# Storing each group's gates in four quarters over four tiles in a hybrid decoder step

### What does this kernel compute?

```python
def block_fn(xb):                                  # PEER, 128 tokens
    ...
    idx = jnp.take_along_axis(cand_idx, pos, axis=-1)
    gate = jax.nn.softmax(best, axis=-1)
    u = expert_u[idx]
    act = jax.nn.gelu(jnp.einsum('thkd,td->thk', u, xb).astype(jnp.float32), approximate=False)
    vv = expert_v[idx]
    return jnp.einsum('thk,thkd->td', (gate * act).astype(xb.dtype), vv)
```

### What was edited?

The store of a group, until now one transfer of 2 MB when the group's last unit is copied, becomes four transfers of 32 of the 128 experts each (512 KB). They are started after the tile in which the group ends and after each of the next three. A group's semaphore now counts four transfers, and both places that wait for it wait for all four.

```diff
+GSTORES = 4
...
                     if part == 0:
                         for n in range(2):
-                            sp.wait_ge(g_stored[n], 16 * ((GROUPS + 1 - n) // 2))
+                            sp.wait_ge(g_stored[n], 16 * GSTORES * ((GROUPS + 1 - n) // 2))
                     load_g(0, part)
...
                 if g >= 2 and col == 0:
-                    act.wait_ge(g_stored[g % 2], 16 * (g // 2))
+                    act.wait_ge(g_stored[g % 2], 16 * GSTORES * (g // 2))
                 nc.scalar.activation(G_st[g % 2][:, :, col:col + UNIT], bank(4 + n % 4).rearrange("p (q k) -> p k q", q=UNIT),
                                      ACT.Copy).then_inc(g_used, 1)
-                if n % UPG == UPG - 1:
-                    act.wait_ge(g_used, n + 1)
-                    act.dma_start(G_dram[g], G_st[g % 2][:, :, :]).then_inc(g_stored[g % 2], 16)
+
+            def store_gates(g, part):
+
+                of = slice(part * CHUNKS // GSTORES, (part + 1) * CHUNKS // GSTORES)
+                act.wait_ge(g_used, UPG * (g + 1))
+                act.dma_start(G_dram[g][:, of, :], G_st[g % 2][:, of, :]).then_inc(g_stored[g % 2], 16)
...
                 if two is not None:
                     keep_unit(2 * two + 1)
+                g, part = divmod(c - U1 - (SPAN - 2), SPAN)
+                if 0 <= g < GROUPS and part < GSTORES:
+                    store_gates(g, part)
```

### What did one profiled run look like?

One profiled execution on the slowest core, in us unless ns is written; L12 is line 12 of the kernel. 1 busy time (PEld: TensorE's weight loads), 2 busy tenths in 40 slices (PEclk: granted clock), 3 DMA queues, 4 the chain that ended last, 5 costly groups with the idle time before them and its releaser, 6 DMA issues.

```text
span 2071.6 us, 33162 instructions
## 1 busy us (share of the span) xinstructions
PE 2020.1 (98%) x12589; PEld 1882.1 (91%) x12589; DVE 1429.7 (69%) x2384; ACT 864.7 (42%) x1409; POOL 924.8 (45%) x541
## 2 busy tenths in 40 slices
PE   7999999999999999999999999999999999999998
PEld 7998799999999999999999999999988888888886
DVE  4403844343313369999997888876788888888886
ACT  4322421222233344455556766765333333333333
POOL 4432422343434333377775654654534444444440
PEclk9999999999999999999999999999999999999999
DMA  4220045422223322366779999999999999999994
GB/s 158 92 82 31 21 143 204 170 95 86 87 82 135 112 72 72 97 213 220 233 251 359 339 349 356 353 326 379 401 368 372 376 381 395 378 378 378 380 378 164
DMA packets 168126, 490.09 MB, mean 237 GB/s; under 512 B 17656, under 2 KB 58872, under 8 KB 166200
## 3 DMA queue, kind: packets, MB, share of 16 engines
q1 hardware_dynamic: 101176, 269.10, 36.3%
q0 software_dynamic: 46080, 167.79, 22.1%
q10 hardware_dynamic: 20736, 51.39, 6.3%
HBM read 426.11 MB, written 62.11 MB: 236 GB/s over the span
## 4 chain that ended last, share of the span: by engine, by line
PE 65%; DVE 19%; DMA 11%; POOL 2%; issue 1%; ACT 0%; DVEq 0%; ACTq 0%; POOLq 0%
PE pair L680 32%; PE pair L1004 26%; DMA erow<-in_urows,row_idx 8%; DVE erow L1856 4%; DMA erow<-in_urows,x_idx 3%; DVE o2a L1869 3%; DVE w_lo L1862 2%; DVE eq L1812 2%; POOL erow L651 2%; PE pair L854 1%; DVE eq L1810 1%; DVE pos L1783 1%; PE pair L897 1%; PE pair L788 1%; PE pair L760 1%
## 5 line engine op out<-in xcount | busy, mean ns | idle before, releaser
L591 POOL TENSOR_TENSOR w_lo<-w_raw,w_hi 128x1024 fp32r<-128x1024 f32 x160 | 404.3, 2534 | 528.5 <-ACT w_hi L1054 528.3
L968 PE MATMUL pair<-h_hi,w_hi 128*128 128x384 f32 x1024 | 357.8, 349 | 6.5 <-DVE w_lo L1862 4.2
L968 PE MATMUL pair<-h_lo,w_hi 128*128 128x384 f32 x1024 | 347.9, 340 | 0.0
L968 PE MATMUL pair<-h_hi,w_lo 128*128 128x384 f32 x1024 | 347.5, 339 | 0.0
L1054 ACT ACTIVATE w_hi<-w_raw 128x1024 fp32r<-128x1024 f32 x243 | 256.2, 1055 | 192.1 <-PE pair L680 118.7
L1004 PE MATMUL pair<-w_hi,p_hi 128*128 128x512 f32 x768 | 303.3, 395 | 2.5 <-DVE p_lo L1912 2.5
L1862 DVE TENSOR_TENSOR w_lo<-w_raw,w_hi 128x1024 fp32r<-128x1024 f32 x208 | 254.5, 1224 | 70.5 <-ACT w_hi L1362 64.4
L1004 PE MATMUL pair<-w_hi,p_lo 128*128 128x512 f32 x768 | 303.0, 395 | 0.0
L1004 PE MATMUL pair<-w_lo,p_hi 128*128 128x512 f32 x768 | 303.0, 395 | 0.0
L651 POOL DMA_INDIRECT erow<-in_urows,row_idx x128 | 220.7, 1724 | 180.2 <-DVE row_act L1856 160.7
L651 POOL DMA_INDIRECT erow<-in_vrows,row_idx x128 | 180.2, 1407 | 245.2 <-DVE y_tok L1899 229.2
(11 more groups left out here) (352 smaller groups left out, 3541.4 us busy)
## 6 DMA issues: line engine op xcount, KB each, us to landing
w_raw<-in_wtiles SPq DMA_DIRECT2D x368, 512.0 KB, 5.6
a_scratch<-a_ring ACTq DMA_DIRECT2D x128, 192.0 KB, 5.2
g_scratch<-g_st ACTq DMA_DIRECT2D x12, 2048.0 KB, 13.4
pg<-g_scratch SPq DMA_DIRECT2D x64, 384.0 KB, 9.3
pa<-a_scratch SPq DMA_DIRECT2D x64, 384.0 KB, 5.6
c_ring<-in_c0T SPq DMA_DIRECT2D x32, 256.0 KB, 2.8
o_cs<-cn_ring SPq DMA_DIRECT2D x32, 256.0 KB, 2.0
x_in<-in_x SPq DMA_DIRECT2D x8, 272.0 KB, 5.3
```

Source lines behind the costliest of these rows:

```text
L591: nc.gpsimd.tensor_tensor(w_lo[r % RING][:, :, :], w_raw[r % RING][:, :, :], w_hi[r % RING][:, :, :].bitcast(F32), ALU.subtract).then_inc( ...
L968: mm = nc.tensor.matmul(out[:, 0:ND], w[r][:, k, :], flat(x_part)[:, k, 0:ND], start=(k == 0 and w is w_hi and x_part is H_hi), stop=(k == ...
```

### How long did it take before?

| what | value |
|---|---|
| median of 3 runs | 2067.82 us (2066.64 to 2074.22) |
| profiled execution: its own time, its span | 2073.28 us, 2071.6 us |
| TensorE matmul busy | 2020.1 us, 98% |
| VectorE, ScalarE, GpSimd busy | 69%, 42%, 45% |
| mean granted clock | 0.993 |
| DMA, 1090 to 1470 us | 355 GB/s |

### What happened to the run time?

New time over old: 0.9924, so faster.

The kernel takes 2053.94 us (median of 4 runs, 2051.7 to 2055.35) against 2068.27 us before (the three runs above and a fourth): a ratio of 0.9924, 95% interval 0.9906 to 0.9943, or 14.3 us. The profiled executions, 2054.55 us after and 2073.28 us before, lie further apart than the medians, since that of before is 5 us above its median. What follows is an account of those two, whose spans differ by 18.8 us.

A forecast was written before the change was run, and what follows sets the result against it. The prediction took TensorE to set the time, held up once a group by late gathered rows. From 2068 us it took off 16 for late rows and added 4 for slipped weight loads: 2056 us, range 2045 to 2071 us.

The forecast's parts named there:

- Late rows hold up TensorE once a group: Group stretch: a row gathered beside a 2 MB store takes about 14 us, and TensorE stands 1.6 us before the gate unit.
- at most 21 us to give: Eleven periods of 30.1 us against the quickest of 28.2 us: late rows and clock drops cost at most about 21 us.
- three quarters of it come: Group stretch: of the 21 us at most that late rows cost, about 16 us are taken as won.
- Spreading works because a row competes with a quarter of the store at a time: Group stretch: with 512 KB beside each of four tiles, a row should land in well under 14 us.
- The ring of four row buffers: Gathered rows: four buffers, about nine rows used in a period, tolerate a row of some 9 to 12 us by estimate.
- Three more issues a group: ScalarE in the group stretch: the added store issues cost it about 1 us, which it has spare.
- The late last quarter: After the last group: it lands some 5 us later than the 2 MB store, weight loads slip as much; 4 us charged.
- The sum: Whole kernel: 2068 minus 16 won in the groups plus 4 charged at the end, 2056 us.

### Why was the prediction right?

The main cause: before the change, while a group's store of 2 MB in pieces of 16 KB lasted, the rows that GpSimd gathers came late, VectorE waited up to 6.5 us for one, and the one-hots that it makes next reached TensorE late by way of ScalarE. In the eleven periods between the first and the last group's end TensorE stood idle for 13.3 us and lost another 5 us by estimate to the lower clock behind the longest gaps. That stretch took 331.2 us and takes 311.2 us now, with TensorE always busy. Two properties of the change each bring this about, or nearly, without the other. With one whole store a group laid out in pieces of 4 KB instead of 16 KB the stretch took 312.9 us; with four stores over four tiles whose pieces stayed at 16 KB it took 311.2 us. The totals of these two were 2054.5 and 2053.5 us, beside 2053.9 us for the change and 2068 to 2070 us before.

Point by point:

- *Late rows hold up TensorE once a group.* The way is shown, the count is a little lower: TensorE waited seven times in the eleven periods, 0.9 to 3.2 us each. With the whole store kept, and VectorE not waiting for rows (it multiplied resident rows instead), the stretch took 311.2 us.
- *The 331.2 us have at most 21 us to give, from the quickest period of 28.2 us, and three quarters of it come.* The bound was right, the share too small: 20.0 us came in the profiled executions, all that lay above TensorE's own pace. The quickest period seen before, 28.2 us, was already that pace; the mean after is 28.3. The profiled execution before was 5 us above its median, so for a median one the share may have been nearer 15 us, which no trace shows.
- *Spreading works because a row competes with a quarter of the store at a time.* It fits, but is half of the story. Four stores over four tiles in pieces of 16 KB took 2053.5 us. But the prediction read the change as a matter of time alone and didn't see that slices of the expert dimension also cut each partition's run in DRAM from 16 KB to 4 KB. With all four quarters started at once, nothing spread, the kernel still took 2055.9 us beside 2074.2 us before, and the stretch 318.3 us. The count of packets of 8 KB and more, 1926 before and 390 after, holds that fact, and it can be worked out from the shapes.
- *The ring of four row buffers tolerates a row that takes 9 to 12 us.* Not measured as such. It fits that waits for rows of at most 2.5 us at a time no longer delay the one-hots.
- *Three more issues a group cost ScalarE about 1 us, which it has spare.* Right: an issue takes 0.41 us (median), and TensorE never waits in the stretch.
- *The late last quarter slips the weight loads behind it by some 5 us and costs 4 us.* The wait is there, and its price was mis-sized: little or nothing came of it. The last quarter starts 13.1 us after the group ends, as foreseen, but the first read of the gates from DRAM comes 22.0 us after it in place of 12.9, so 9 us later and not 5. From 1418 to 1439 us the chain of waits runs through this store and a weight tile behind the read:

```profile
1418.04 8.80 DMA g_scratch<-g_st
1428.35 10.64 DMA w_raw<-in_wtiles
```

ScalarE stands 9.3 us for a weight tile there, and TensorE has a gap of 2.96 us from it. Yet the last group's end to the down phase takes 98.6 us in place of 99.1. In that stretch TensorE waited five times before, 4.2 us for the low parts of weights, and three times now, 4.7 us with that gap; in the 100 us behind the last group's end it is busy for 95.35 us, before for 95.65. With the last group alone stored at once, the read came 5 us sooner and the stretch took 97.9 us. With VectorE not waiting for rows it took 93.2 us. So rows hold this stretch more than the gates do. From 1442 us on the chain after the change runs mainly through them:

```profile
1442.74 11.33 DMA erow<-in_urows,x_idx
1455.60 9.35 DMA erow<-in_urows,x_idx
1466.47 6.97 DMA erow<-in_urows,x_idx
```

- *The sum.* 2068 minus 16 plus 4 gave 2056 us; 2053.94 us were measured. That it came within 2 us is in part luck. In the profiled executions the terms are 20.0 us won and nothing paid at the end, against 16 and 4, so both erred by 4 us the same way. The medians lie 4.5 us closer together than those executions, and the down phase took 1.6 us more, which wasn't foreseen. Near the end TensorE waits some 5 us both before and after; behind that wait the granted clock stayed at its upper level before, and fell to its lower one after, for 3.4 us, so that the next 12 matmuls of the chain took 4.57 us in place of 3.04, 1.5 of the 1.6 us. First after, then before (stretch, length, busy times, and third from the end the share of the full clock):

```profile
2027.80:2032.37 4.57, 4.57 (x13) 3.21 (x14) 1.74 (x4) 1.66 (x3) 0.00 (x0) 0.63 0.25 94
```

```profile
2048.12:2051.16 3.04, 3.04 (x13) 2.22 (x14) 1.44 (x4) 1.67 (x3) 0.00 (x0) 1.00 0.03 8
```

The down phase took 547.7 us in the four kernels without such a fall there and 548.9 to 549.3 us in the four with one. Why it falls in some and not in others stays open.

Also open is whether turns between queues are taken piece by piece. While a store in 16 KB pieces lasted, its queue moved 279 to 334 KB per us and the rows 70 to 83; with 4 KB pieces, started at once, 167 and 164 from 8 to 10 us behind the group's end. That bears it out. But in the 4 us before, the small pieces too moved four times what the rows did, perhaps because at times no row was being moved, and no run varied the pieces of the rows.

### What carries over to other kernels?

- Beside small transfers that something waits for, a large background transfer can do harm by the length of its pieces as well as by its size; here 4 KB in place of 16 KB took 18.3 of the 20.0 us. Work out the contiguous run per partition on both sides before and after a split: which axis is cut decides it.
- When a large transfer makes a small one late, try the piece length first. It costs one change of layout and no further issues, but whatever stands behind the large transfer in its queue comes later. Four transfers over four tiles did the same here without that, and doing both brought no more.
- Follow a transfer to its waiter before pricing it. The late first read of the gates looked costly and wasn't, since rows held that stretch in any case.

### What did the runs show of the hardware?

The store of 2 MB in pieces of 16 KB took 3.5 to 4.8 times the bytes of the gathered rows, which go in pieces of 4 KB, while both were under way (334 to 70 KB per us at the most). With the store in pieces of 4 KB the two were about equal from 8 us behind the group's end on (167 to 164), though not before. The store, with its quarters started at once, was then on its way for longer, until 13.3 to 19.7 us behind the group's end in place of 11.9 to 13.0. One more wait comes with it, that of what stands behind the store in the same queue: ScalarE's waits for its activation stores rose from 2.0 us to 27.4 us with four quarters at once, and to 42.9 us with one transfer in small pieces. Not all of that is the pieces' doing: with the store in 16 KB pieces and no wait for rows they were 10.8 us.
